# Projection matmuls that stream and write their columns from last to first

### What is the reference?

```python
def conv_ffn(h, w_up, conv_w, conv_b, w_down):
    z = dwconv(h @ w_up, conv_w, conv_b, FFN_CONV // 2)
    g, v = jnp.split(z, 2, axis=-1)
    return (jax.nn.silu(g) * v) @ w_down

def chunk_mlp_mix(h, w_in, g_v, w_s, b_s, w_out):
    bsz, length, _ = h.shape
    z = jax.nn.gelu(h @ w_in)
    u, v = jnp.split(z, 2, axis=-1)
    v = rmsnorm(v, g_v).reshape(bsz, length // CHUNK, CHUNK, A_GROUPS, A_WIDTH // A_GROUPS)
    s = jnp.einsum('gpq,bnqgc->bnpgc', w_s, v) + b_s.T[None, None, :, :, None]
    return (u * s.reshape(bsz, length, A_WIDTH)) @ w_out
...
def diff_attn_layer(x, norm_g, w_in, w_out, lq1, lk1, lq2, lk2, subln_g, lambda_init, cos, sin, cid):
    h = rms_norm(x, norm_g)
    q, k, v, gate = jnp.split(h @ w_in, 4, axis=-1)
...
    return x + o @ w_out
...
def shared_kv(x, kv_norm, w_kv, cos, sin):
    k, v = jnp.split(rms_norm(x, kv_norm) @ w_kv, 2, axis=-1)
...
def swa_layer(x, norm_g, w_in, w_out, sinks, k_sh, v_sh, cos, sin):
    q, gate = jnp.split(rms_norm(x, norm_g) @ w_in, 2, axis=-1)
...
    return x + (o * jax.nn.silu(gate)) @ w_out
```

### What does the change do?

In five places the moving operand's columns and the output's columns in PSUM are both indexed from the last to the first. The stationary operand, the number and order of the instructions, and every wait stay as they are, and each result lands at the same address as before. Where the operand has two groups of columns, both the groups and the columns in them are turned round.

```diff
--- before.py
+++ after.py
@@ -1870,7 +1870,7 @@
 
                     xs = [x[:, k0 + i, tok * step:tok * step + P] for x in (xh, xl)]
                     for n, (x, w) in enumerate(((0, whi), (0, wlo), (1, whi))):
-                        mm = pe.matmul(ps[:, bank + tok, :], xs[x], w[:, r % 4, i, :],
+                        mm = pe.matmul(ps[:, bank + tok, ::-1], xs[x], w[:, r % 4, i, ::-1],
                                        start=first and i == 0 and n == 0, stop=last and i == 1 and n == 2)
                     return mm
 
@@ -1917,7 +1917,7 @@
                     for i in range(2):
                         ws = [w[:, r % 4, i, c * P:c * P + P] for w in (whi, wlo)]
                         for n, (w, x) in enumerate(((0, xh), (0, xl), (1, xh))):
-                            mm = pe.matmul(ps[:, bank + c, 0:n_tok], ws[w], x[:, 2 * r + i, 0:n_tok],
+                            mm = pe.matmul(ps[:, bank + c, n_tok - 1::-1], ws[w], x[:, 2 * r + i, n_tok - 1::-1],
                                            start=first and i == 0 and n == 0, stop=last and i == 1 and n == 2)
                     if last and c < 3 and counted:
                         mm.then_inc(bank_done, 1)
@@ -1929,11 +1929,11 @@
 
                 def product(c, i):
 
-                    both = ps[:, bank + c, :].rearrange("p (b q) -> p b q", q=T)
+                    both = ps[:, bank + c, :].rearrange("p (b q) -> p b q", q=T)[:, ::-1, ::-1]
                     k = 2 * r + i
-                    pe.matmul(both, whi[:, r % 4, i, c * P:c * P + P], xt_[:, :, k * T:k * T + T],
+                    pe.matmul(both, whi[:, r % 4, i, c * P:c * P + P], xt_[:, :, k * T:k * T + T][:, ::-1, ::-1],
                               start=first and i == 0, stop=last and i == 1, skip_group_check=True)
-                    return pe.matmul(ps[:, bank + c, 0:T], wlo[:, r % 4, i, c * P:c * P + P], xth[:, k, :],
+                    return pe.matmul(ps[:, bank + c, T - 1::-1], wlo[:, r % 4, i, c * P:c * P + P], xth[:, k, ::-1],
                                      start=False, stop=last and i == 1, skip_group_check=True)
 
                 if tile is not None:
@@ -2408,11 +2408,11 @@
                 for c in range(4):
                     if r == 0 and c % 2 == 0:
                         pe.wait_ge(sem("pair_read"), chunk * 2 + c // 2 - 1)
-                    y = ps[:, c // 2, c % 2 * T:c % 2 * T + T].rearrange("p (b q) -> p b q", q=P)
+                    y = ps[:, c // 2, c % 2 * T:c % 2 * T + T].rearrange("p (b q) -> p b q", q=P)[:, ::-1, ::-1]
                     for i in range(2):
                         ws = [w[:, r % 4, i, c * P:c * P + P] for w in (whi, wlo)]
                         for n, (w, x) in enumerate(((0, xmh_), (0, xml_), (1, xmh_))):
-                            mm = pe.matmul(y, ws[w], token_cols(x, (2 * r + i) * L), start=r + c % 2 + i + n == 0,
+                            mm = pe.matmul(y, ws[w], token_cols(x, (2 * r + i) * L)[:, ::-1, ::-1], start=r + c % 2 + i + n == 0,
                                            stop=r == 7 and i == 1 and n == 2, skip_group_check=True)
                     if r == 7 and c == 1:
                         mm.then_inc(sem("pair_done"), 1)
```

### Where does the old version spend its time?

The page is one execution under the profiler, slowest core; times in us unless marked ns, Lnnn a source line. Parts: engine busy times, 40 slices in busy tenths (PEclk is TensorE's granted clock), DMA queues, the critical chain, the costliest instruction groups (busy, mean ns, idle before and its releaser), DMA issues.

```text
span 2307.6 us, 34559 instructions
## 1 busy us (share of the span) xinstructions
PE 2272.8 (98%) x13313; PEld 1988.1 (86%) x13313; DVE 1566.6 (68%) x2108; ACT 1135.2 (49%) x1700; POOL 103.1 (4%) x202
## 2 busy tenths in 40 slices
PE   6999999999999999999999999999999999999998
PEld 5888888887888888888888889999999999878987
DVE  6988777777798865666656777566566645655655
ACT  3455444433465543555445554544444444565544
POOL 0010100011100000000000001000000000100000
PEclk8999999999999999999999999999999999999999
DMA  9999788788867755555655555444444444543453
GB/s 385 407 387 377 252 273 263 252 315 309 301 219 268 245 197 188 183 195 182 197 170 198 193 192 166 158 153 139 136 153 140 164 154 161 167 136 123 137 184 127
DMA packets 230041, 493.05 MB, mean 214 GB/s; under 512 B 9682, under 2 KB 12520, under 8 KB 226824
## 3 DMA queue, kind: packets, MB, share of 16 engines
q1 hardware_dynamic: 210384, 432.05, 54.6%
q0 software_dynamic: 14272, 50.99, 6.7%
q10 hardware_dynamic: 5256, 8.20, 1.1%
HBM read 488.49 MB, written 2.10 MB: 213 GB/s over the span
## 4 chain that ended last, share of the span: by engine, by line
PE 86%; DVE 6%; DMA 5%; issue 2%; ACT 1%; SPq 0%; POOLq 0%; DVEq 0%; ACTq 0%
PE ps L1873 31%; PE ps L1920 22%; PE ps L1934 14%; PE ps L1936 7%; DMA ada<-in_ada_w 4%; PE ps L2415 4%; DVE wlo L1127 2%; DVE acc L1195 2%; PE ps L2238 1%; DVE acc L1136 1%; PE ps L2400 1%; PE ps L2257 1%; PE ps L2046 1%; DMA raw<-in_a_w_in 1%; PE ps L2384 1%
## 5 line engine op out<-in xcount | busy, mean ns | idle before, releaser
L1127 DVE TENSOR_TENSOR wlo<-raw,whi 128x1024 fp32r<-128x1024 f32 x720 | 872.1, 1221 | 501.3 <-ACT whi L582 500.1
L582 ACT ACTIVATE whi<-raw 128x1024 fp32r<-128x1024 f32 x720 | 756.7, 1057 | 811.4 <-PE ps L1873 400.3
L1934 PE MATMUL ps<-xt__59,whi 128*128 128x512 f32 x1408 | 498.3, 399 | 1.2 <-DVE h L1345 0.7
L1936 PE MATMUL ps<-xt__59,wlo 128*128 128x256 f32 x1408 | 395.4, 281 | 0.0
L1873 PE MATMUL ps<-whi,xt__59 128*128 128x512 f32 x1024 | 328.1, 396 | 3.1 <-DVE xt__59 L1264 3.0
L1934 PEld LDWEIGHTS ps<-xt__59,whi 128*128 128x128 f32 x1408 | 264.5, 188 | 68.6 <-DVE h L1345 2.2
L1920 PE MATMUL ps<-xmh__60,whi 128*128 128x272 f32 x1088 | 322.7, 297 | 0.6 <-DVE h L1345 0.3
L1920 PE MATMUL ps<-xmh__60,wlo 128*128 128x272 f32 x1088 | 314.9, 289 | 0.0
L1920 PE MATMUL ps<-xml__61,whi 128*128 128x272 f32 x1088 | 313.0, 288 | 0.0
L1936 PEld LDWEIGHTS ps<-xt__59,wlo 128*128 128x128 f32 x1408 | 266.0, 189 | 0.1
L1873 PEld LDWEIGHTS ps<-whi,xt__59 128*128 128x128 f32 x1024 | 193.7, 189 | 43.9 <-issue 3.8
(11 more groups left out here) (338 smaller groups left out, 3258.8 us busy)
## 6 DMA issues: line engine op xcount, KB each, us to landing
raw<-in_a_w_in SPq DMA_DIRECT2D x128, 1024.0 KB, 5.3
raw<-in_ffn_w_up SPq DMA_DIRECT2D x88, 1024.0 KB, 5.0
ada<-in_ada_w POOLq DMA_DIRECT2D x96, 512.0 KB, 4.5
raw<-in_a_w_out SPq DMA_DIRECT2D x48, 1024.0 KB, 5.9
raw<-in_ffn_w_down SPq DMA_DIRECT2D x44, 1024.0 KB, 5.0
mods<-in_ada_w SPq DMA_DIRECT2D x64, 512.0 KB, 10.2
raw<-in_b_w_in SPq DMA_DIRECT2D x32, 1024.0 KB, 5.4
ada<-in_ada_w SPq DMA_DIRECT2D x16, 1024.0 KB, 8.9
```

The lines of the kernel that those rows point to most:

```text
L582: act.activation(whi[:, r % 4], raw[:, r // 2, r % 2], ACT.Copy).then_inc(hi_ready, 1)
L1127: dve.tensor_tensor(wlo[:, r % 4], raw[:, r // 2, r % 2], whi[:, r % 4].bitcast(F32), ALU.subtract).then_inc(lo_ready, 1)
L1934: pe.matmul(both, whi[:, r % 4, i, c * P:c * P + P], xt_[:, :, k * T:k * T + T], start=first and i == 0, stop=last and i == 1, skip_group_ ...
L1936: return pe.matmul(ps[:, bank + c, 0:T], wlo[:, r % 4, i, c * P:c * P + P], xth[:, k, :], start=False, stop=last and i == 1, skip_group_ch ...
```

### How fast was the old version?

| | us |
|---|---|
| time, median of 3 (range) | 2304.86 (2303.58 to 2307.65) |
| the profiled execution's own time | 2309.56 |
| its span in the profile | 2307.6 |
| TensorE matmuls busy | 2272.8 |
| TensorE weight loads busy | 1988.1 |
| VectorE busy | 1566.6 |
| ScalarE busy | 1135.2 |

### Faster or slower?

The edit cost 0.9% of the run time.

The changed kernel takes 2326.79 us (median of 4, 2325.81 to 2327.45) against 2305.19 us before (median of 4): 21.6 us more, ratio 1.009 with a 95% interval of 1.0077 to 1.0104. Its profiled execution took 2326.46 us, with a span of 2324.5 us and a mean granted clock of 0.996, so the clock is not what changed. The profiled execution of before took 2309.56 us, longer than each of its four timed ones, so the two spans differ by 16.9 us only. Set side by side start by start, 3.4 us of the missing part lie between 527 and 603 us. TensorE waited for the low part of weights (`wlo`) there three times in the trace of before, 2.3 us in all, and never in the trace of after.

A forecast was written before the change was run, and what follows sets the result against it. The prediction took TensorE to bound the kernel; with the same matmuls at the same pace and no instruction added, the sum was zero: 2305 us, range 2298 to 2380, leaving room for a small set-up cost but not a doubled pace.

The forecast's parts named there:

- the likeliest case: Whole kernel: time within 0.2% of before, forecast as no change at 2305 us; chance 0.60.
- a set-up cost of at most 13 us: All 13,313 matmuls, most of them edited: 1 ns of set-up for each turn would add at most 13 us.
- if an operand walked backwards is read and written at the same pace, the sum is zero: Edited matmuls: backward SBUF reads and PSUM writes keep the forward pace, so the time changes by zero.
- The path: TensorE bounds the kernel wherever the change acts, busy 2272.8 of 2307.6 us; edited lines make up 78% of the chain.
- The reading of the full pace: Back-to-back matmuls before: one column per cycle at 2.4 GHz, 227 ns for 512 columns, some 12 to 14 ns left over.
- The readers of the results: Instructions that read the matmul results: unaffected, since every reader waits for whole matmuls.
- The rival: SBUF read or PSUM write pairs columns only in rising order: column time doubles, kernel near 4100 us; no separate chance.
- a rule on access patterns: Skill's rule that non-contiguous PSUM access significantly slows matmuls; whether a backward walk counts was left open, with no size.

### Why was the prediction right in its range and missed the likeliest case?

**What the time did.** The forecast was no change, 2305 us, with a range of 2298 to 2380 and a chance of 0.37 for slower. The kernel takes 2326.79 us, 0.9% more. The range holds it; the likeliest case, given 0.60, did not come. That the range holds it is owed to its width: no sum stands behind its upper end of 2380 us. The one term that the forecast put a size on, a set-up cost of at most 13 us, ends at 2318 us, below the measured time.

**The main cause.** Reading the streamed weights of a 512-column matmul from SBUF in falling order costs 6.7 ns a matmul in a long back-to-back run, 233.3 for 226.7. With only the read turned round, in the units that stream 512 weight columns, the kernel took 2327.78 us and 480 such matmuls took 112.24 us, as with the full change; with only the PSUM output turned round it took 2303.17 us (ratio 0.9994) and the 480 took 109.56, against 109.06 in the kernel before; with those units put back and everything else left backward, 2304.98 us. The cause is shown, not argued.

**The sum.** 4,128 matmuls stream 512 weight columns. The steps from start to start can be added up in two traces, that of the changed kernel and that of the same kernel with only these units put back to forward. After the first 134 us, 3,456 of the matmuls took 21.0 us more backward, 6.1 ns each. That is less than 6.7 because a forward stream starts at about 233 ns and needs some ten matmuls to reach 226.7, while a backward one has 233.3 almost from the start. The 384 of the second block's first stage were slower already (84 in 19.47 us before, 19.60 after, 231.8 and 233.3 ns) and add 0.8 us. The 4,032 matmuls of 272 columns gave back 1.0 us together, the 768 of 256 columns nothing. That makes 20.8 us. The other 288 of 512 columns run in the first 134 us, where the DMA engines are fully busy (396 GB/s in the first 130 us) and TensorE waits for results of VectorE and for DMAs. The long run of matmuls behind that stretch starts at 134.08 us in the kernel before, 132.75 with the units put back and 133.47 after the change, so their part is lost in the scatter between executions. 20.8 us is found and 21.6 us was measured; the four times of the kernel before lie 4 us apart.

**The step that failed.** It is "if an operand walked backwards is read and written at the same pace, the sum is zero", which the forecast took as the likeliest. It holds for the write, and for reads of 256 columns in two groups, of 272 and of 320 (272: 125 ns forward, 124.5 backward; 320: 147 either way). It fails for long reads: 4.1 ns more at 448 columns, 6.7 at 512. The term for a small set-up cost had been sized at 1 ns on 13,313 matmuls, at most 13 us. It came to about 6 ns on some 3,500 matmuls and next to nothing on the others; the kernel lost 21.6 us. So the term's worst case was 8 us too small, although it was spread over more than three times as many matmuls.

**What was right.** The path was right: TensorE is at 98 to 99% busy, and outside the first 134 us what a matmul lost in pace went into the time. The reading of the full pace was right: 512 columns at one per cycle of the 2.4 GHz level are 213.3 ns, and 13.4 ns are left over. After the change 20 ns are left over. In cycles of that level a matmul went from 544 to 560. The readers of the results were unaffected, also as said: VectorE's and ScalarE's busy times changed by under 4 us.

**The rival.** The forecast's strongest other way was that the read or write path handles two columns at once only in rising order, which would have doubled the column time, to about 4100 us. It did not come: 320 columns backward still take 147 ns, 133 of which are the columns at full pace. The forecast had left open whether a rule on access patterns applies. The Trainium skill, SBUF — State Buffer, section "Door 1: The DMA port swizzle", says that "any non-contiguous PSUM access pattern significantly slows down matmuls" and that SBUF accesses stay at full bandwidth while they hit one 16-byte line more than once. A backward walk in PSUM is not slowed (2303.17 us), so it doesn't count as non-contiguous in that sense. In SBUF four neighbouring float32 values share a line in either direction, so by that rule backward reading would cost nothing. The measured 6.7 ns at 512 columns is what decides.

**Why the up projection pays nothing.** It, too, streams 512 columns backward, in two groups of 256 with a 256-column matmul after each. A pair took 353.3 ns on average both before (236 + 117) and after (238 + 115). Two groups as such don't protect: a 512-column stream from two weight rows, each row walked backward, took 233.8 ns against 227.1 forward. What differs is that the pair did not run at its tight pace in the kernel before: 353.3 ns for 768 columns leave some 33 ns over for two matmuls, 17 each, where uniform 512-column streams leave 13.4. It can run tighter. In a kernel whose down projection was edited to hold several forms of the matmul, the first part of the up projection has the same matmuls as before, forward, and a pair took 346.7 ns there, 13.3 left over for each. The timeline (start us, us, engine, line, operation), the kernel before first, 11 pairs each:

```profile
699.84 0.40 PE L1934 MATMUL ps<-xt__59,whi 128*128 128x512 f32 x1
...
703.73 0.40 PE L1934 MATMUL ps<-xt__59,whi 128*128 128x512 f32 x1
```

```profile
699.89 0.39 PE L1968 MATMUL ps<-xt__59,whi 128*128 128x512 f32 x1
...
703.70 0.40 PE L1968 MATMUL ps<-xt__59,whi 128*128 128x512 f32 x1
```

So the forward pace isn't fixed by the form of the matmul alone, and set against 346.7 ns the backward pair is 6.6 ns slower too. In the same way the first stage of the second block, where the forward pace was 231.8 ns, lost only 1.5 ns. The reading that fits is that the backward walk takes away a favourable rhythm, and a stretch that doesn't have it has little to lose. It is argued, not shown, and doesn't fit everywhere: with a plain 512-column stream in the pair, 353.3 ns forward became 355.8 backward, though that pair hadn't the tight pace either.

**What stays open.** How the rhythm comes about. A uniform forward stream begins with steps between 227 and 236 ns and settles at 226.7 within some ten matmuls; a backward one settles at 233.3. Loading 64 or 32 instead of 128 stationary columns leaves the backward pace at 233.3 and 233.4 and makes the forward one worse (230.0, 231.7). This suggests that the fast pace depends on how the stream and the load of the next operand fall together, but no run showed the mechanism inside the engine. Nor did one show why a backward stream leaves over the same 20 ns at every width from 448 to 512 columns and no more than a forward one at 320, or why the forward one leaves over 13.4 ns at 512 columns and 16 to 17 at 448 to 496.

### What carries over to other kernels?

Where TensorE is the bottleneck and streams 512 columns of fp32r at a time, read the moving operand in rising order: a falling one cost up to 6.7 of 227 ns, 3%, a matmul. A result that must land mirrored was had for nothing by turning the PSUM side instead, and at 256, 272 and 320 columns turning the read cost nothing either. No run had another type. Judge a pace by the time of a long back-to-back run divided by its count; the page's mean time of a matmul mixes in the overlap, and 1 ns on ten thousand matmuls is 10 us.

### What did the hardware show that was not expected?

- The direction of the PSUM write is free: 227 ns for 512 columns with only the output written backward. So is the order of two 256-column halves, exchanged on both sides with each walked forward: 227 ns.
- The direction of the SBUF read is free for 256 (in two groups), 272 and 320 columns and costs 4.5, 4.1, 3.3, 3.4 and 6.7 ns at 384, 448, 480, 496 and 512.
- Backward, a matmul of 448, 480, 496 or 512 columns takes its columns at one per cycle of the 2.4 GHz level and 20 ns more, whatever the width.
- The same forward pair of matmuls (512, then 256 columns) took 353.3 ns throughout one kernel and 346.7 in a stage of another.
- A smaller stationary operand made a forward stream of 512 columns slower, not faster: 226.7 ns with 128 stationary columns, 230.0 with 64, 231.7 with 32.
- The mean pace of the backward 512-column stream is the steadier of the two: 233.3 ns whether 128, 64 or 32 columns are loaded and whichever tile they come from, where the forward one ranges from 226.7 to 231.8.
